# Storing expert results with two transfers per expert instead of six, the column strips named in the destination

## The chip, the cores and the metric

The kernel runs on one core of one Trainium2 chip. The metric is the device time of one execution in microseconds (us), and smaller is better. The median of three runs of the kernel before is 1750.01 us (lowest 1747.65, highest 1751.89).

## The reference, cut to what matters

A two-layer decoder step over 544 tokens (512 of a prompt and 32 of a decoding batch), in 32-bit floats, with model width 1024. Each layer has a mixer (a gated recurrence in layer 0, differential attention in layer 1) and then a mixture of experts. Only the mixture of experts bears on this case: 16 experts of hidden width 256, of which a router picks two for each token.

```
hid = silu(h @ w_gate[e]) * (h @ w_up[e]) * gate        for the 2 chosen experts e of each token
out = sum over the chosen e of hid @ w_down[e]          w_gate, w_up: 1024 x 256, w_down: 256 x 1024
h   = h + out
```

Each expert has 3 MB of weights, and they are read once for each layer: 48 MB a layer.

## The kernel before, in words

Each layer's mixture of experts works on token slots. The tokens are scattered to a table in device memory, `slots_x`. Each expert then loads a block of 96 slots (`CAP` = `WIDE` + `NARROW` = 64 + 32), computes on them, and stores 96 rows of 1024 floats to a second table, `slots_y`. When all experts are done, `combine_block` gathers the rows of `slots_y` back to the tokens with indirect transfers of GpSimd (L1691), and VectorE adds them to the residual (L1714). If an expert has over 96 tokens, the rest goes through an extra loop of blocks (`Fori` up to `MORE`), which these inputs hardly use.

The expert stage is pipelined over the 16 experts, and no planner is in it; the order is written out by hand for each engine. TensorE does, for each expert e: gate and up projections (L1583 for the 64 wide slots, L1588 for the 32 narrow ones), the transposes of the next expert's block (L1560), the down projection of expert e-1 (L1608 wide, L1612 narrow), the transposes of the hidden block (L1596, L1597). ScalarE does, for each e: silu of e (L1457, L1458), half of the copy of the next transposed block (L1450), then `y_store` for e-1. VectorE multiplies by the up projection (L1508), copies the other half (L1502), copies the narrow result of e-1 (`y_narrow`, L1524), and copies the hidden block (L1515, L1517).

To fill the 128 rows of a PSUM bank, the results lie in strips. The wide result has 64 rows; its columns 0 to 511 lie in partitions 0 to 63 and its columns 512 to 1023 in partitions 64 to 127 (2 strips, 2 KB in each partition). The narrow result has 32 rows in 4 strips of 256 columns (1 KB in each partition). `y_store` copies the wide result out of PSUM into `YW` (L1464), and then stores strip by strip: two transfers for the wide strips (L1468), and, after VectorE's copy into `YN`, four for the narrow ones (L1471). All six are issued from ScalarE's own queue. The buffers `YW` and `YN` exist twice (`NB` = 2), so the store of expert e waits for all transfers of expert e-2 (`y_out`), on ScalarE and on VectorE. TensorE's down projection waits for `y_a` and `y_v`, the two copies of the expert before.

The weights and the blocks of slots are loaded from SyncE's queue (L919 gate and up, L925 down, L1415 the block), one queue in the order written. There are five weight slots (`EXPERT_SLOTS`), and a slot is loaded again when TensorE is done with it; so the loads for the last expert are issued when TensorE has finished expert 10. In layer 0 the queue then also prefetches three 2 MB tiles for the next stage (L129), one after each of the gate and up projections 12 to 14. At the end of the stage TensorE waits for all stores (L1632, L1633) before the barrier at the block's end (L1645).

Of the kernel before, what the change touches and what calls it, by code (L numbers as in the profile page):

```python
# [13 lines left out]
P = 128  # L14
# [9 lines left out]
HB = 512  # L24
# [4 lines left out]
WIDE, NARROW = 64, 32  # L29
# [3 lines left out]
SLOTS = (EXPERTS + MORE) * CAP  # L33
SLOTS_X = EXPERTS * TOK
EARLY, EXPERT_SLOTS = 3, 5
NB, STORES = 2, 6
PAGE, PAGES = 128, 16
PAST = PAGE * PAGES
LEVELS = (8, 16, 32, 64, 128)
# [108 lines left out]
def loads_before(n, u):  # L148
    return len(range(u, EXPERTS, n))
# [1228 lines left out]
class Experts:  # L1378
# [65 lines left out]
    def scalar(self, act):  # L1444

        k, nc, half, E, y_out = self.k, self.nc, DC // 2, EXPERTS, self.y_out

        def turn_out(j, u):
            act.wait_ge(self.x_turned, j + 1)
            nc.scalar.activation(self.XT[u][:, half:DC, :], k.ps[1][:, 0:half * CAP].rearrange("p (c n) -> p c n", c=half), ACT.Copy)\  # L1450
                .then_inc(self.xt_a, 1)

        def silu(j, u):
            act.wait_ge(self.gu_done, j + 1)
            if not isinstance(j, int) or j >= NB:
                act.wait_ge(self.h_turned, j - NB + 1)
            nc.scalar.activation(self.SW[u][:, :], k.ps[2][:, 0:P], ACT.Silu).then_inc(self.silu_done, 1)  # L1457
            nc.scalar.activation(self.SN[u][:, :], k.ps[3][:, 0:P], ACT.Silu).then_inc(self.silu_done, 1)  # L1458

        def y_store(j, u, row, stored):  # L1460
            act.wait_ge(self.down_done, j + 1)
            if stored is not None:
                act.wait_ge(y_out[u], stored)
            nc.scalar.activation(self.YW[u][:, :], k.ps[5][:, :], ACT.Copy).then_inc(self.y_a, 1)  # L1464
            act.wait_ge(self.y_a, j + 1)
            rows_at = lambda at, n: self.slots_y[row + at:row + at + n, :] if isinstance(row, int) else self.slots_y[bass.ds(row + at, n), :]
            for n in range(2):
                act.dma_start(rows_at(0, WIDE)[:, n * HB:(n + 1) * HB], self.YW[u][n * WIDE:(n + 1) * WIDE, :]).then_inc(y_out[u], 16)  # L1468
            act.wait_ge(self.y_v, j + 1)
            for n in range(4):  # L1470
                act.dma_start(rows_at(WIDE, NARROW)[:, n * 2 * P:(n + 1) * 2 * P], self.YN[u][n * NARROW:(n + 1) * NARROW, :])\  # L1471
                    .then_inc(y_out[u], 16)

        def store_of(e):
            y_store(e, e % NB, e * CAP, 16 * STORES * (e // NB) if e >= NB else None)

        turn_out(0, 0)
        for e in range(E):
            silu(e, e % NB)
            if e + 1 < E:  # L1480
                turn_out(e + 1, (e + 1) % NB)
            if e:
                store_of(e - 1)
            if e == 1:
                self.routing.exponentials(act)
        store_of(E - 1)
        act.wait_ge(self.routing.blocks_ready, 1)
        more = self.more_blocks(act)
        with act.Fori(0, MORE) as i:
            with act.If(i < more):  # L1490
                turn_out(i + E, 0)
                silu(i + E, 0)
                y_store(i + E, 0, i * CAP + E * CAP, i * (16 * STORES) + 16 * STORES * loads_before(NB, 0))
# [1070 lines left out]
```

## Time and profile before

| | us |
|---|---|
| median of 3 runs | 1750.01 |
| profiled execution, its own time | 1762.13 |
| its span, first to last instruction | 1760.4 |
| TensorE busy | 1365.0 |
| VectorE busy | 756.6 |
| ScalarE busy | 388.4 |
| GpSimd busy | 171.0 |
| bytes moved | 347.56 MB, mean 197 GB/s |

The profile is of one execution, on one core. The two expert stages lie at 583 to 761 us and at 1544 to 1725 us of the span, with the combining after each. Engines are TensorE (PE, and PEld for its weight loads), VectorE (DVE), ScalarE (ACT), GpSimd (POOL) and SyncE (SP); an engine's name with a q is its instruction queue, which issues transfers. The core has 16 DMA engines, and "DMA share" is their mean busy share. The queue q1 holds the transfers that SyncE issues, q10 those that ScalarE issues, q0 those of GpSimd. A DMA packet is one contiguous piece of a transfer, or one 4-byte write to a semaphore that reports an engine's part as done.

### The profile page before, as it was taken

The numbers are of one execution on the slowest core, as the hardware profiler recorded it, in microseconds if no ns is written. First come the engines' busy times: TensorE is split into PE (matmuls) and PEld (weight loads), VectorE is DVE, ScalarE is ACT, GpSimd is POOL, SyncE is SP. The second block draws the span as 40 slices with busy tenths as digits, with TensorE's granted clock in tenths as the row PEclk, the third lists the DMA queues.
The fourth block names the chain that finished last, engine by engine and source line by source line (L and its number), as shares of the span: only waits on it lengthen the run. The fifth ranks groups of instructions, "written<-read, shape, count | busy, mean of one in ns | idle before, by whom it ended". The sixth has DMA issues, their size and how long they took to land. (4 is left out here: it accounts for less than half of the span.)

```text
span 1760.4 us, 29140 instructions
## 1 busy us (share of the span) xinstructions
PE 1365.0 (78%) x11207; PEld 787.7 (45%) x11207; DVE 756.6 (43%) x1922; ACT 388.4 (22%) x1062; POOL 171.0 (10%) x242
## 2 busy tenths in 40 slices
PE   3998989886689898909998755776666678899880
PEld 2445555554456555504444343444434234565440
DVE  4215465546655321142001186777677235521115
ACT  2013333334111111112011033333333211121111
POOL 1002232223101000020000010000000000100002
PEclk9999989998789899958998968888888878999995
DMA  5131333113423899730221169999999871499934
GB/s 195 48 125 57 105 105 105 53 62 110 159 108 114 331 366 356 258 112 19 93 99 48 62 250 376 339 361 355 360 361 369 297 263 55 158 324 349 339 91 159
DMA packets 132156, 347.56 MB, mean 197 GB/s; under 512 B 22012, under 2 KB 51887, under 8 KB 123824
## 3 DMA queue, kind: packets, MB, share of 16 engines
q1 hardware_dynamic: 115652, 315.21, 49.9%
q0 software_dynamic: 4992, 17.83, 2.8%
q10 hardware_dynamic: 11372, 12.62, 2.3%
q8 instruction: 92, 1.51, 0.3%
q14 instruction: 48, 0.39, 0.1%
HBM read 302.09 MB, written 43.52 MB: 196 GB/s over the span
## 5 line engine op out<-in xcount | busy, mean ns | idle before, releaser
L404 PE MATMUL bank<-wring,xT 128*128 128x512 f32 x512 | 236.8, 623 | 24.4 <-ACT gla_fin L527 16.0
L2283 DVE STREAM_TRANSPOSE wring<-wring 128x1024 f32<-128x1024 f32 x128 | 153.6, 1224 | 54.4 <-DMA wring<-cache_k 52.8
L404 PEld LDWEIGHTS bank<-wring,xT 128*128 128x128 f32 x512 | 101.3, 200 | 153.0 <-issue 131.7
L2173 PE MATMUL bank<-wring,sa_q 128*32 128x128 f32 x2048 | 88.6, 345 | 104.2 <-DVE sa_red L2292 96.8
L2173 PEld LDWEIGHTS bank<-wring,sa_q 128*32 128x32 f32 x2048 | 77.7, 140 | 113.1 <-issue 103.6
L1304 PE MATMUL bank<-wring,xT 128*128 128x512 f32 x256 | 120.0, 621 | 0.0
L774 PE MATMUL bank<-xT,wring 128*128 128x512 f32 x256 | 111.9, 595 | 0.0
L682 DVE COPY_PREDICATED gla_att<-level_masks,bank 128x512 f32<-128x512 int32 x48 | 35.1, 731 | 93.3 <-PE bank L794 93.2
L774 PEld LDWEIGHTS bank<-xT,wring 128*128 128x128 f32 x256 | 48.1, 190 | 59.3 <-issue 59.3
L1304 PEld LDWEIGHTS bank<-wring,xT 128*128 128x128 f32 x256 | 49.6, 201 | 55.5 <-issue 55.3
L794 PE MATMUL bank<-gla_qe,gla_ke 128*128 128x128 f32 x384 | 53.3, 297 | 4.7 <-DVE gla_att L682 4.7
L1935 PE MATMUL bank<-attn_q_xT,wring 128*128 128x512 f32 x128 | 55.7, 594 | 0.0
L1841 POOL COPY sa_q<-sa_q_rep 32x64 f32<-32x64 f32 x64 | 16.8, 262 | 380.0 <-PE bank L2173 240.1
L794 PEld LDWEIGHTS bank<-gla_qe,gla_ke 128*128 128x128 f32 x384 | 50.0, 209 | 7.9 <-DVE gla_att L682 7.4
L1508 DVE TENSOR_TENSOR hgrn_g<-hgrn_g,bank 128x128 f32<-128x128 f32 x32 | 7.8, 285 | 84.3 <-ACT hgrn_g L1457 84.3
L560 ACT ACTIVATE gla_diff<-gla_diff 128x512 f32<-128x512 f32 (+1 forms) x48 | 30.3, 632 | 60.6 <-DVE gla_diff L650 51.5
L1508 DVE TENSOR_TENSOR attn_qo<-attn_qo,bank 128x128 f32<-128x128 f32 x32 | 7.8, 284 | 82.9 <-ACT attn_qo L1457 82.9
L329 PE MATMUL bank<-ident,attn_k 128*128 128x128 f32 (+1 forms) x40 | 8.2, 383 | 44.4 <-DVE attn_k L384 43.4
L2207 PE MATMUL bank<-wring,sa_at 128*32 128x512 f32 x256 | 34.2, 656 | 9.5 <-DMA wring<-cache_v 9.5
L2138 PE MATMUL bank<-attn_kT,attn_qo 64*128 64x128 f32 (+3 forms) x128 | 33.6, 609 | 8.8 <-PEq L1912 8.8
L2207 PE MATMUL bank<-xT,sa_at 128*32 128x512 f32 x256 | 35.6, 679 | 5.2 <-DMA xT<-cache_v 5.2
L732 POOL TENSOR_TENSOR gla_ke<-gla_k,gla_diff 128x544 f32<-128x544 f32 x8 | 10.7, 1343 | 297.0 <-ACT gla_diff L555 297.0
(420 smaller groups left out, 2260.4 us busy)
## 6 DMA issues: line engine op xcount, KB each, us to landing
wring<-cache_k SPq DMA_DIRECT2D x128, 512.0 KB, 5.9
wring<-cache_v SPq DMA_DIRECT2D x64, 512.0 KB, 7.7
xT<-cache_v SPq DMA_DIRECT2D x64, 512.0 KB, 6.4
moe_wd<-moe_w_down SPq DMA_DIRECT2D x20, 1024.0 KB, 14.4
wring<-moe_w_gate SPq DMA_DIRECT2D x18, 1024.0 KB, 11.4
wring<-moe_w_up SPq DMA_DIRECT2D x18, 1024.0 KB, 14.9
wring<-a_w_in SPq DMA_DIRECT2D x16, 1024.0 KB, 8.7
moe_wgu<-moe_w_gate SPq DMA_DIRECT2D x14, 1024.0 KB, 10.1
```

Source lines behind the costliest of these rows:

```text
L404: last = nc.tensor.matmul(bank[:, :], xT[:, c, cols(t)], w[:, c, :], start=(c == 0), stop=(c == DC - 1))
L560: nc.scalar.activation(diff[i % 2][:, 0:w], diff[i % 2][:, 0:w], ACT.Exp).then_inc(exp_ready, 1)
L682: nc.vector.copy_predicated(A[:, :, :], bcast(k.levelmask[:, i, :].bitcast(I32), 1, [P, PT, P]), k.ps[3 + i % 2][:, :].rearrange("p (c n) ...
L774: last = nc.tensor.matmul(bank[:, :], lhsT, k.xT[:, c, 0:SEQ], start=(c == 0), stop=(c == DC - 1))
L794: last = nc.tensor.matmul(k.ps[3 + i % 2][:, part], KE[i][:, part], QE[i][:, part], start=True, stop=True)
L1304: last = nc.tensor.matmul(bank[:, :], k.xT[:, c, cols(t)], w[:, c, :], start=(c == 0), stop=(c == DC - 1))
L1841: ch(pool.tensor_copy(self.Q[b % 2][part, :, 2 * c:2 * c + 2, at:at + DEC_T], self.rep[part, 2 * c:2 * c + 2, :, b * DEC_T:(b + 1) * DEC_T ...
L1935: last = nc.tensor.matmul(bank[:, :], w[:, c, (h % 4) * P:(h % 4 + 1) * P], q_xT[:, c, 0:SEQ], start=(c == 0), stop=(c == DC - 1))
L2138: nc.tensor.matmul(P_SCORE[c][:, 0:w], qT[rows_c, h, i * P:(i + 1) * P], kT[rows_c, h, 0:w], start=True, stop=True).then_inc(p_scored, 1)
L2173: last = nc.tensor.matmul(out.rearrange("p (r x) -> p r x", r=GROUP), Q[b % 2][:, h, i, :], keys.K[s % 2][:, :, at:at + QUAD], start=(i == ...
L2207: last = nc.tensor.matmul(VALUE[n][QUAD * r:QUAD * (r + 1), :], AT[:, p, :], keys.V[v_s % 2][:, r, n * HB:(n + 1) * HB], start=(g == 0), s ...
L2283: nc.vector.transpose(page, page).then_inc(keys_turned, 1)
```

## The change

The two stores of the wide strips become one, and the four of the narrow strips become one. The source is now the whole tile of 128 partitions, and the destination is a view of the rows in `slots_y` whose outermost dimension counts the strips: (2, 64, 512) for the wide result and (4, 32, 256) for the narrow one. The same bytes go to the same places in pieces of the same size. `STORES`, by which the waits on `y_out` are counted, goes from 6 to 2.

```diff
-NB, STORES = 2, 6
+NB, STORES = 2, 2
...
             act.wait_ge(self.y_a, j + 1)
             rows_at = lambda at, n: self.slots_y[row + at:row + at + n, :] if isinstance(row, int) else self.slots_y[bass.ds(row + at, n), :]
-            for n in range(2):
-                act.dma_start(rows_at(0, WIDE)[:, n * HB:(n + 1) * HB], self.YW[u][n * WIDE:(n + 1) * WIDE, :]).then_inc(y_out[u], 16)
+            act.dma_start(rows_at(0, WIDE).rearrange("r (n c) -> n r c", n=2), self.YW[u][:, :]).then_inc(y_out[u], 16)
             act.wait_ge(self.y_v, j + 1)
-            for n in range(4):
-                act.dma_start(rows_at(WIDE, NARROW)[:, n * 2 * P:(n + 1) * 2 * P], self.YN[u][n * NARROW:(n + 1) * NARROW, :])\
-                    .then_inc(y_out[u], 16)
+            act.dma_start(rows_at(WIDE, NARROW).rearrange("r (n c) -> n r c", n=4), self.YN[u][:, :]).then_inc(y_out[u], 16)
```

## Rows read from the trace of the kernel before

**Rows 1.** The page: transfers in 40 slices of the span, 44 us each.

```profile
DMA  5131333113423899730221169999999871499934
GB/s 195 48 125 57 105 105 105 53 62 110 159 108 114 331 366 356 258 112 19 93 99 48 62 250 376 339 361 355 360 361 369 297 263 55 158 324 349 339 91 159
```

**Rows 2.** Windows: length, busy us (instructions) of each engine, PEclk, DMA share, GB/s.

```profile
600.00:640.00 40.00, 40.00 (x544) 23.46 (x540) 8.33 (x30) 9.19 (x21) 0.00 (x0) 1.00 1.02 382
640.00:680.00 40.00, 37.35 (x515) 22.44 (x518) 7.17 (x24) 5.85 (x16) 0.00 (x0) 1.00 1.03 359
...
1600.00:1640.00 40.00, 34.64 (x488) 21.07 (x488) 6.44 (x21) 5.31 (x14) 0.00 (x0) 1.00 1.03 339
```

**Rows 3.** Timeline, layer 0, ScalarE (ACT) and its queue over one expert.

```profile
649.25 0.60 ACT L1464 ACTIVATE moe_norm_w<-bank 128x512 f32<-128x512 f32 x1 [2.41 <-PE bank L1612]
649.88 1.30 ACTq L1468 DMA_DIRECT2D slots_y<-moe_norm_w  x2
651.22 2.02 ACTq L1471 DMA_DIRECT2D slots_y<-hgrn_g  x4
655.11 0.28 ACT L1457 ACTIVATE hgrn_g<-bank 128x128 f32<-128x128 f32 x1 [5.26 <-PE bank L1588]
```

**Rows 4.** Timeline, TensorE (PE): starts of four wide gate-up groups, and one wait for a block.

```profile
639.95 3.67 PE L1583 MATMUL bank<-moe_wgu,hgrn_g 128*64 128x256 f32 x32
...
649.48 3.67 PE L1583 MATMUL bank<-wring,hgrn_g 128*64 128x256 f32 x32
...
1659.61 3.67 PE L1583 MATMUL bank<-moe_wgu,attn_qo 128*64 128x256 f32 x32
...
1666.42 0.88 PE L1560 MATMUL bank<-ident,attn_qo 96*128 96x96 f32 x8 [1.25 <-DMA attn_qo<-slots_x]
...
1670.47 3.67 PE L1583 MATMUL bank<-wring,attn_qo 128*64 128x256 f32 x32
```

**Rows 5.** Stores by line: issue durations, ns min/median/max.

```profile
L1468 ACTq DMA_DIRECT2D slots_y<-moe_norm_w x64: 473/540/1628, 602.2 to 1715.2; - x64
L1471 ACTq DMA_DIRECT2D slots_y<-hgrn_g x64: 432/445/1503, 603.4 to 751.8; - x64
```

**Rows 6.** Queues in 600 to 760 us: packets, MB, share of 16 engines' time.

```profile
q1 hardware_dynamic: 10363, 43.33, 76.7%
q10 hardware_dynamic: 5632, 6.30, 12.0%
```

**Rows 7.** Queues in 1560 to 1722 us, same columns.

```profile
q1 hardware_dynamic: 7198, 37.08, 66.6%
q10 hardware_dynamic: 5632, 6.30, 13.3%
```

**Rows 8.** Queues in 0 to 14 us: ScalarE's setup transfers, the last rows their issues.

```profile
q10 hardware_dynamic: 108, 0.03, 1.0%
...
row_weights<-b_lambda_q ACTq DMA_DIRECT2D x2, 0.2 KB
row_weights<-b_lambda_k ACTq DMA_DIRECT2D x2, 0.2 KB
column_weights_by_row<-norm_mix_w ACTq DMA_DIRECT2D x2, 4.0 KB
```

**Rows 9.** Queues in 1001 to 1009 us: nearly only stores to device memory.

```profile
q1 hardware_dynamic: 576, 2.23, 71.4%
issues: line engine op xcount, KB each, median us to landing
v_prompt<-attn_v SPq DMA_DIRECT2D x1, 2048.0 KB, 6.7
```

**Rows 10.** Windows in attention, TensorE idle and then busy; columns as in rows 2.

```profile
1235.00:1240.00 5.00, 0.00 (x0) 0.00 (x0) 0.00 (x0) 0.91 (x6) 0.00 (x0) 0.94 1.02 415
1240.00:1245.00 5.00, 1.95 (x40) 1.98 (x44) 4.54 (x16) 1.52 (x7) 0.00 (x0) 0.50 1.03 414
1245.00:1250.00 5.00, 5.00 (x56) 2.47 (x49) 4.66 (x16) 0.94 (x4) 0.00 (x0) 0.88 0.68 236
```

**Rows 11.** Timeline, end of layer 0's expert stage: last copy, last stores, first gather.

```profile
747.47 0.60 ACT L1464 ACTIVATE moe_norm_w<-bank 128x512 f32<-128x512 f32 x1 [3.34 <-PE bank L1612]
748.10 2.14 ACTq L1468 DMA_DIRECT2D slots_y<-moe_norm_w  x2
750.27 2.01 ACTq L1471 DMA_DIRECT2D slots_y<-hgrn_g  x4
760.60 0.98 POOL L1691 DMA_INDIRECT hgrn_g<-slots_y,moe_slot_i  x1 [180.21 <-PEq L1683]
```

**Rows 12.** Timeline, layer 1: the first gather.

```profile
1725.00 0.99 POOL L1691 DMA_INDIRECT attn_qo<-slots_y,moe_slot_i  x1 [183.56 <-POOLq L1645]
```

## The prediction, made before the changed kernel ran

> **What bounds the kernel now.** I read the page's slices first, to place the two expert stages. Near 580 to 760 us and 1540 to 1725 us the transfers fill most of the time [rows 1]. Inside the stages the windows show two resources full at once: the 16 DMA engines at a share of 1.02 to 1.03, and TensorE at 40.00 of 40 us, then 37.35 and 34.64 [rows 2]. The share can pass 1 because neighbouring packets on one engine overlap slightly; it means full.
>
> The timeline gives the period. Early in layer 0 one gate-up group follows the other by 649.48 - 639.95 = 9.53 us, with TensorE dense. Late in layer 1 it is 1670.47 - 1659.61 = 10.86 us, with TensorE waiting 1.25 us for a block of slots that stands in SyncE's queue behind weights [rows 4]. So TensorE's own work is 9.5 us an expert, and that of each DMA engine nearly the same: the stage has no room for more work on any one DMA engine. That is what I ask of the change.
>
> ScalarE has room. It issues six transfers in 649.88 to 653.24, and the next thing it needs, the end of the narrow gate-up matmuls, comes at 655.1 [rows 3].
>
> **What the change takes away.** Four issues an expert. The medians are 540 and 445 ns [rows 5], so the issues go from 2 x 0.54 + 4 x 0.45 = 2.9 us to about 1.0. Those 1.9 us end in ScalarE's wait for TensorE [rows 3] and are worth nothing; nobody waits for ScalarE there. Were that wait gone, they would be worth 32 x 1.9 = 61 us, but TensorE's end of L1588 sets it, not the issues. At the stage's end the last issues end at 752.3 and the gather starts at 760.6, 8 us that are not spent on issuing [rows 11]; I put nothing down there either, at most 1.9 us a layer.
>
> Semaphore packets go too. The 5632 packets of 16 experts are 352 each: 128 + 128 pieces and 6 x 16 semaphore writes [rows 6]. Those are 4 bytes; a few ns each spread over 16 engines is nothing.
>
> **What it adds: the stores sit on few DMA engines.** How many engines does one transfer use? The setup transfers tell. ScalarE issues 12 there: six of one row (four lambda rows, two gains) and six of 8 rows of 512 B. With 16 semaphore writes each, that would be 54 pieces + 192 = 246 packets. The trace has 108 [rows 8]: 6 x (1 + 1) + 6 x (8 + 8). So a transfer of one row ran on one engine and one of 8 rows on 8, while one of 64 or 32 rows writes 16 semaphores. A transfer is dealt out along its outermost dimension, and the count there limits the engines. The changed destinations have 2 and 4 outermost. In the setup both sides had the same count, so the rows can't say which side rules when they differ (here 128 partitions against 2 or 4); I take the smaller, as pieces of both sides have to pair up. So: the wide store on 2 engines, the narrow one on 4. No row tells which engines; I assume always the same first ones, so that both stores meet there.
>
> The Trainium skill, DMA: Bandwidth & Descriptors, section "Why a DMA increments its semaphore by 16 and not by 1", states it for both sides: the number of engines is the largest up to 16 that divides the outermost counts of source and destination, and they are the lowest-numbered ones. By that rule, the 108 packets agree; which engines they were no run here shows. The Trainium skill, same page, section "Rules for kernel authors", also advises to coalesce many small transfers into a large one, by which two for six would be no loss: its time would be that of the last rival below.
>
> **The cost on one engine.** The two busiest engines get one whole wide strip, 64 x 2 KB, and a narrow strip, 32 x 1 KB: 163,840 B an expert, where each of 16 had 24,576 B. The speed of one engine at stores is bounded from two rows. Undisturbed, 2.23 MB took 0.714 x 8 us x 16 = 91.4 us of engine time: 24.4 GB/s [rows 9], so 6.7 us an expert. Amid loads, 6.30 MB took 0.133 x 162 x 16 = 345 us: 18.3 GB/s [rows 7], so 9.0 us. The other layer's rows give 20.5 GB/s [rows 6]. These two hold with all 16 engines full; with 14 of them half idle the memory is freer. I take 7.5 us, somewhat nearer to the undisturbed one: 120 us a layer.
>
> The loads stay spread over all engines: 0.767 x 160 = 122.7 us on each in layer 0 from 600 us, prefetch included [rows 6], and 0.666 x 162 = 107.9 us in layer 1 from 1560 [rows 7]. Loads ran at 43.33 MB / (122.7 x 16) = 22.1 GB/s per engine there, and at 415 / 16 / 1.02 = 25.4 in attention [rows 10], so with idle neighbours they may shrink by up to 13%, 16 us; I take 6.
>
> So per expert, while loads run, the busy engine has about 9.5 us of loads (the period of 10.86 without 1.3 of stores) and 7.5 of stores, 17 us, against TensorE's 9.5. All loads need that engine's share, so everything goes at its pace while loads run. The place of the stall: `NB` = 2 lets two stores be in flight. ScalarE waits for the store of e-2 ahead of its copy L1464; queued behind on ScalarE are the silu and the copy of the next block; TensorE's down projection waits for that copy, VectorE's `y_narrow` has the same wait with `hidden_out` behind it. With two stores in flight the busy engine always has work, so the pace is its work and no more.
>
> After the last weights have landed, five experts are left with stores alone: 7.5 us of work under TensorE's 9.5, so 2 us idle each, 10 us in layer 1; in layer 0 the prefetch fills most of that, 3 us left. Add 2 us for the last store to land and the barrier.
>
> Layer 0: 117 + 120 + 3 + 2 = 242, so the first gather comes at 842 where it was 760.6 [rows 11]: +81. Layer 1: 102 + 120 + 10 + 2 = 234, so 1794 where it was 1725.0 [rows 12]: +69. Together +150. The profiled execution took 1762.13 us (span 1760.4), 12 above the median of the runs; its successor would have a span near 1910, and the median goes from 1750 to **1900 us**.
>
> Its own range: stores at 6.7 us and loads at full shrink give 107 + 107 + 5 and 92 + 107 + 16, so +58 and +50: 1858. Stores at 9.0 and no shrink give 123 + 144 + 3 and 108 + 144 + 5, so +109 and +92: 1951.
>
> **TensorE's clock** is a side cost that I put at nothing. In attention the granted clock was 0.94 in an idle 5 us, 0.50 (1.2 GHz) in the 5 us after, 0.88 in the next [rows 10]. With 7 us idle in 17 it would fall each period, and if 5 us of work ran at half speed, 2.5 us are lost: 12 us of TensorE in a period of 17, covered. Without the cover it would be 2.5 x 32 = 80 us.
>
> **The rivals.**
>
> Stores on few engines, but cheaper: packets of a store (tile to memory) overlap packets of a load (memory to tile) on one engine, because they use opposite sides of it. For it: shares of 1.03. Against: 1.03 is little, and with stores in the mix the bytes per second fall from 415 [rows 10] to 359 [rows 2]. If half the store work overlapped, a layer gains 60 us back and idles more: 117 + 60 + 5 and 102 + 60 + 31 leave +21 and +28: 1800 us. A first engine that moves on from transfer to transfer would spread the stores and end here or below.
>
> Stores on few engines, and dearer: the two stores in flight don't overlap their starts, so each period adds the copy (0.6), an issue (0.54) and the time from issue to the first piece, 6.7 - 5.7 = 1.0 us [rows 3, 5, 9], 2.1 us x 30 = 64: 1964 us. For it: the engines might take one transfer of ScalarE at a time. Against: 64-row stores were issued before every 0.5 us without a pause [rows 3].
>
> The other side, not slower: the chip deals by the source's 128 partitions, and all stores keep 16 engines. One place decides: whether the smaller outermost count limits the engines. Then the busy engines have 1.2 us of stores an expert as before, the 1.9 us of ScalarE stay hidden, and the time is 1749 us, within 0.2%; a gain beyond 0.2% (3.5 us) needs both stage ends to get shorter by 1.9 us. For it: the same pieces and bytes, sources of 128 rows. Against: 108 packets and not 246 [rows 8].
>
> **How the numbers follow.** My forecast 0.65 (1858 to 1951), cheaper 0.13 (1765 to 1858), dearer 0.12 (1951 to 2060), not slower 0.10. The range of 1790 to 1990 takes the forecast whole, three quarters of the cheaper case and half of the dearer one: 0.8. A measurement of this kernel can't tell a difference under 0.2% from none; of the last case 0.07 is the same and 0.03 faster, and the rest, 0.90, slower.
>
> **What would show it.** In the profile after: q10 at 256 + 2 + 4 = 262 packets an expert, 4192 a stage, instead of 5632; two issues an expert, near 0.5 us each; `slots_y` landing 15 us or more after its issue, from 6.7; gate-up groups about 17 us apart up to expert 11 and 9.5 to 10 us after; ScalarE's L1464 waiting for transfers and not for TensorE; the mean DMA share while loads run down to about 0.63 (9.5 + 1.2 us of work per engine in 17); a granted clock under 1.00. If q10 keeps 16 semaphore writes a transfer (288 packets an expert), the step from the setup's packets is wrong, and with it everything. If packets are 262 but the period is near 11 us, the sum of loads and stores on one engine is wrong.

## The result: 5.5% slower

The changed kernel takes 1854.74 us (median of 4 runs, 1844.67 to 1858.14), the kernel before, on the same chips, 1750.95. The ratio is 1.0546, with a 95% interval of 1.0506 to 1.0586: 89 to 103 us slower, 95 in the middle; the two medians are 104 apart. The forecast was slower, 1900 us, with a range of 1790 to 1990, so side and range hold; the size was 150 us where 95 to 104 came. The time lies 3 us below my likeliest case's own range (1858 to 1951), in the stretch that I had given to the cheaper rival at 0.13.

The profiled execution took 1844.67 us, span 1842.9. Its page shows the expert stages emptier than before, where the slices were full [rows 1]:

```profile
DMA  5133141113616876630131079999998760886624
GB/s 186 46 120 101 54 142 59 50 59 116 220 52 253 311 269 230 241 119 31 57 129 46 25 243 366 360 364 362 361 357 334 270 226 32 327 298 221 256 92 157
```

The windows over the stage (columns as in rows 2) answer to [rows 2]. TensorE is busy for 27 to 32 of 40 us where it was for 35 to 40; the DMA share is 0.72 to 0.83 instead of 1.02; and the granted clock is no longer 1.00.

```profile
600.00:640.00 40.00, 32.28 (x412) 18.79 (x408) 6.18 (x23) 7.27 (x16) 0.00 (x0) 0.91 0.83 301
640.00:680.00 40.00, 27.48 (x365) 17.12 (x365) 4.45 (x15) 3.56 (x9) 0.00 (x0) 0.83 0.72 269
...
1620.00:1660.00 40.00, 27.16 (x354) 15.90 (x344) 3.62 (x12) 2.96 (x8) 0.00 (x0) 0.87 0.80 288
```

One short window in that stage tells most of it:

```profile
631.00:637.00 6.00, 6.00 (x100) 4.48 (x98) 0.82 (x3) 0.60 (x1) 0.00 (x0) 0.91 0.13 53
```

A share of 0.13 is 2 of 16, and 53 GB/s are 26.5 for each of two engines. What they move is stores and, at first, load pieces (columns as in rows 6):

```profile
q10 hardware_dynamic: 109, 0.20, 8.8%
q1 hardware_dynamic: 32, 0.11, 4.7%
```

So two engines still work through stores and their part of the last loads, while the other 14 have nothing to do.

The queues, over 600 to 815 us and over 1604.6 to 1808 us, the same parts of the two stages as [rows 6, 7]:

```profile
q1 hardware_dynamic: 10369, 43.38, 55.4%
q10 hardware_dynamic: 4192, 6.29, 8.0%
```

```profile
q1 hardware_dynamic: 7196, 37.06, 50.1%
q10 hardware_dynamic: 4192, 6.29, 8.9%
```

The same bytes, and 4192 packets a stage where 5632 were: 16 x (256 pieces + 2 + 4 semaphore writes). So the wide store ran on two engines and the narrow one on four. What the issues (the ACTq rows, in which ScalarE hands a transfer to the DMA engines) do was not forecast. By line (ns min/median/max of one):

```profile
L1467 ACTq DMA_DIRECT2D slots_y<-moe_norm_w x32: 540/547/5788, 602.5 to 1794.6; - x32
L1469 ACTq DMA_DIRECT2D slots_y<-hgrn_g x16: 632/6338/14946, 603.2 to 801.2; - x16
L1469 ACTq DMA_DIRECT2D slots_y<-attn_qo x16: 558/3116/16265, 1608.0 to 1795.2; - x16
```

The issue of the narrow store takes up to 16 us, where one took 0.45 [rows 5]. The timeline of ScalarE over one expert, which answers to [rows 3], shows where that lands:

```profile
640.86 5.79 ACTq L1467 DMA_DIRECT2D slots_y<-moe_norm_w  x1
646.69 14.30 ACTq L1469 DMA_DIRECT2D slots_y<-hgrn_g  x1
661.09 0.28 ACT L1457 ACTIVATE hgrn_g<-bank 128x128 f32<-128x128 f32 x1 [20.26 <-issue]
...
664.43 0.60 ACT L1464 ACTIVATE moe_norm_w<-bank 128x512 f32<-128x512 f32 x1 [2.51 <-DMA slots_y<-hgrn_g]
```

And TensorE over the same stretch:

```profile
648.34 1.07 PE L1609 MATMUL bank<-xT,hgrn_g 128*32 128x256 f32 x16
661.94 0.47 PE L1593 MATMUL bank<-ident,hgrn_g 128*128 128x128 f32 x1 [12.52 <-DVE hgrn_g L1505]
```

ScalarE stands in the issue; that its queue on the busy engines is full then is what the stores by themselves show further down. Silu (L1457) comes after, then VectorE's product (L1505), then the transpose (L1593). The waits over layer 0's stage put it in totals: us in total, times, longest.

```profile
ACT hgrn_g L1457 <- issue: 107.1, 9, 20.3
...
PE bank L1593 <- DVE hgrn_g L1505: 42.3, 8, 12.5
ACT moe_norm_w L1464 <- DMA slots_y<-hgrn_g: 37.4, 12, 5.9
```

So the backlog of the stores is felt at two places: in ScalarE's issue, and in the wait for the buffer at L1464. The trace alone doesn't say which is the cause and which would only move, and that is what the experiments ask.

Where the time went: the wide gate-up matmuls of layer 0 begin at 583.0 (before 582.8) and its gather at 814.2 (before 760.6), +53; in layer 1 from 1588.4 to 1807.8, where it was 1543.8 to 1725.0, +38. The sum is 91, and the stretch between the stages came out 9 us shorter in this execution (774.2 against 783.2). In a kernel below that isn't slower (two stores on all engines) it was 777.0, so this stretch varies by itself.

The packets' records of this run say what the busiest engines did in that time. From 600 us to the gather at 814.2, at least two engines are moving pieces in 212.0 of the 214.2 us, and more than eight in only 121.0; in layer 1, from 1604.6 to 1807.8, in 199.3 and in 103.6 of 203.2. If the two are the same all the time, they have hardly an idle moment, wherever the other engines feel it.

### The profile page after: what moved, and what is told of

Same layout as the page of the kernel before. It is cut to its first block and busy times, and to the rows that moved or that the text cites. A ratio compares the mean times of both kernels' runs of the same rounds, so it can differ in the third digit from the quotient of the medians.

```text
span 1842.9 us, 29012 instructions
## 1 busy us (share of the span) xinstructions
PE 1374.6 (75%) x11207; PEld 798.2 (43%) x11207; DVE 755.6 (41%) x1922; ACT 387.2 (21%) x1062; POOL 171.9 (9%) x242
## 5 line engine op out<-in xcount | busy, mean ns | idle before, releaser
L404 PE MATMUL bank<-wring,xT 128*128 128x512 f32 x512 | 238.3, 627 | 24.4 <-ACT gla_fin L527 16.1
L1505 DVE TENSOR_TENSOR hgrn_g<-hgrn_g,bank 128x128 f32<-128x128 f32 x32 | 7.8, 284 | 141.0 <-ACT hgrn_g L1457 141.0
L1505 DVE TENSOR_TENSOR attn_qo<-attn_qo,bank 128x128 f32<-128x128 f32 x32 | 7.8, 284 | 133.4 <-ACT attn_qo L1457 133.4
L1580 PE MATMUL bank<-wring,hgrn_g 128*64 128x256 f32 x288 | 40.0, 440 | 0.7 <-DVE hgrn_g L1499 0.7
L2395 ACT ACTIVATE pa_s<-pa_s,pa_stat 128x128 f32<-128x128 f32 (+3 forms) x64 | 35.2, 554 | 19.0 <-DVE pa_stat L2264 19.0
L736 POOL TENSOR_TENSOR gla_ke<-gla_k,gla_diff 128x256 f32<-128x256 f32 x40 | 34.9, 872 | 42.3 <-ACT gla_diff L560 42.3
```

Of the source, the lines that this page charges most:

```text
L404: last = nc.tensor.matmul(bank[:, :], xT[:, c, cols(t)], w[:, c, :], start=(c == 0), stop=(c == DC - 1))
L736: nc.gpsimd.tensor_tensor(blocks(KE[j][:, :], size)[:, :, lo], blocks(kk[:, 0:SEQ], size)[:, :, lo], blocks(diff[j % 2][:, 0:SEQ], size)[: ...
L1580: nc.tensor.matmul(out, self.XT[u][:, c, 0:WIDE], moe.WGU[s][:, :, c, n * P:(n + 1) * P], start=(c == 0), stop=(c == DC - 1))
L2395: nc.scalar.activation(PS[n % NS][:, c, 0:w], PS[n % NS][:, c, 0:w], ACT.Exp, bias=st[n % NS][:, 2 + c:3 + c], accum_out=st[n % NS][:, 4 + ...
```

## The experiments

Three theories of how the loss comes about. A: it is work, the sum of loads and stores on the two engines that carry the merged stores. B: it is ScalarE, held in the issue. C: it is the turns, in which a store's small pieces wait behind 8 KB pieces of weights. Against all three stands a fourth: two large stores cost something by themselves, however many engines they use.

**Stores after the kernel's end, by themselves.** Added to the kernel before; each call is a first row, a count of rows, a number of strips, a source, and whether to wait. Four (2, 64, 512) with a wait after the last follow where the lines are left out:

```diff
+            one(0, 64, 1, wide[0:64, :], False)
+            one(64, 64, 1, wide[64:128, :], True)
+            one(128, 64, 2, wide, True)
+            one(192, 32, 4, narrow, True)
+            one(224, 64, 2, wide, False)
+            one(288, 32, 4, narrow, True)
+            one(320, 64, 2, wide, False)
+            one(384, 64, 2, wide, True)
...
```

> The kernel before, with stores of the same shapes issued after its end, one group after the other, with a wait between groups: two of 64 rows x 512 columns; one of (2, 64, 512); one of (4, 32, 256); a (2, 64, 512) with a (4, 32, 256) behind it; two (2, 64, 512); four (2, 64, 512). If the merged wide store runs on two engines, 64 pieces of 0.08 us make it land in 6 to 7.5 us, against 2 to 2.5 for the pair of 64 rows, at a DMA share of 0.125. If narrow and wide share their engines, the pair takes 1.4 us more than the wide one alone. If the first engine is always the same, two wide ones take 11 to 12.5 us and four 21 to 23; if it moved on, 6 to 8 for both. Added to the span: about 60 us.

The timeline of ScalarE's queue, each row an issue; with a wait between groups, the next start is about the landing of the group before:

```profile
1755.86 1.16 ACTq L2484 DMA_DIRECT2D slots_y<-h  x2
...
1758.79 1.09 ACTq L2484 DMA_DIRECT2D slots_y<-h  x1
...
1766.67 0.60 ACTq L2484 DMA_DIRECT2D slots_y<-h  x1
...
1770.01 0.55 ACTq L2484 DMA_DIRECT2D slots_y<-h  x1
...
1779.17 0.55 ACTq L2484 DMA_DIRECT2D slots_y<-h  x1
...
1792.25 0.52 ACTq L2484 DMA_DIRECT2D slots_y<-h  x1
1792.81 4.49 ACTq L2484 DMA_DIRECT2D slots_y<-h  x2
1797.32 4.80 ACTq L2484 DMA_DIRECT2D slots_y<-h  x1
```

The two halves as two stores: 2.9 us. The same bytes as one store: 7.9 us. The merged narrow one: 3.3. Wide and narrow: 9.2, so 1.3 more than the wide one alone; the narrow one stands behind it on the same engines. Two wide ones: 13.1, so 5.2 more. They share their engines too, and the first engine doesn't move on. (The pair, the wide one and the two wide ones are each about half a microsecond longer than I had written.) During a merged store the windows show two engines of 16:

```profile
1781.00:1791.00 10.00, 0.00 (x0) 0.00 (x0) 0.00 (x0) 0.00 (x0) 0.00 (x0) 0.50 0.13 46
```

This gives the work of one expert's stores on a busy engine without any load beside: 5.2 + 1.3 = 6.5 us. And the third and fourth of four wide stores in a row, with no weights anywhere, are held 3.9 and 4.8 us in their issue: the queue's room on one engine ends, by this, somewhat above two such stores (2 x 64 pieces).

**One part of the change alone.** The wide stores merged, four narrow ones:

```diff
+            act.dma_start(rows_at(0, WIDE).rearrange("r (n c) -> n r c", n=2), self.YW[u][:, :]).then_inc(y_out[u], 16)
             act.wait_ge(self.y_v, j + 1)
             for n in range(4):
```

> Only the two wide stores are merged, the four narrow ones stay. Theory A (the pace is the work of the two engines that carry the merged stores): 64 pieces of 2 KB at 0.08 us and a sixteenth of the narrow store make 5.6 us of stores an expert on them instead of 7.1, so about 40 to 50 us of the 95 to 104 lost are back: 1795 to 1815 us. Theory B (ScalarE is held in the issue of the narrow store, which finds the queue full, and silu waits behind it): the queue then holds 64 + 4 x 2 pieces a store instead of 96, ScalarE is held for much less, and the time is near that before, under 1780 us.

Measured: 1833.74 us, ratio 1.043 (1.0381 to 1.048). Most of the loss is still there, but that doesn't refuse theory B, because ScalarE was not freed: the issues of the narrow stores take up to 17.5 us, and silu waits for them nearly as long as in the changed kernel (107.1 us in layer 0).

```profile
ACT hgrn_g L1457 <- issue: 99.8, 8, 21.0
```

Theory A's number was too hopeful. With the durations measured above, a busy engine has 5.2 us of the wide store and eight narrow pieces of 0.043 us, so it is spared 6.5 - 5.5 = 1.0 us an expert, 31 us in all, against 20 measured (1.0546 less 1.043 of 1755), the two intervals together holding some 11 us each way.

The narrow stores merged, two wide ones:

> Only the four narrow stores are merged, the two wide ones stay. Theory A: the four engines get 32 x 0.043 + 8 x 0.08 = 2.0 us of stores an expert instead of 1.0, so 1.0 us more for some 11 experts of a layer: 15 to 25 us slower than before. Theory B: 40 pieces a store fill no queue, so no change, within 0.2%.

Measured: 1759.78 us, ratio 1.0017 (0.9974 to 1.0059): no difference that can be told, where A expected 15 us at least. A as I had priced it, expert by expert, counts a small addition too high. One reading, which no run tests: from 600 us to the gather at some 761 in layer 0 these four engines have 101 to 123 us of loads, by the fastest pieces and by [rows 6], and 16 x 2.0 = 32 us of stores; that fits into the 161 us, if the loads may lag for a while, for which there are five weight slots. Two engines with 104 us of stores don't fit, whatever may lag.

**The same stores from another queue.** SyncE issues the narrow ones:

```diff
+        def store_narrow(e):
+            sp.wait_ge(self.y_v, e + 1)
+            rows = self.slots_y[e * CAP + WIDE:(e + 1) * CAP, :]
+            sp.dma_start(rows.rearrange("r (n c) -> n r c", n=4), self.YN[e % NB][:, :]).then_inc(y_out[e % NB], 16)
...
                 moe.load_down(sp, (e - 1) % NW, e - 1 + NW)
+            if e:
+                store_narrow(e - 1)
```

> Both stores merged as in the change, but SyncE issues the narrow one of the 16 experts, after the down projection's load, so ScalarE isn't held in it. Theory A: the same work on the same two engines, so the time of the change, 1845 to 1860 us. Theory B: ScalarE is free, most of the 95 to 104 us is back, if the loads that now stand behind the narrow store on SyncE's queue don't become late: under 1800 us.

Measured: 1856.89 us, ratio 1.0563 (1.0513 to 1.0612), the time of the change. ScalarE's issues are short again, and so are SyncE's (ns min/median/max):

```profile
L1475 ACTq DMA_DIRECT2D slots_y<-moe_norm_w x32: 522/522/1322, 599.5 to 1806.1; - x32
L1420 SPq DMA_DIRECT2D slots_y<-hgrn_g x16: 537/554/3077, 599.3 to 792.0; - x16
```

ScalarE isn't held in an issue any more, and nothing is won. But the loads did become late, which theory B had made its condition: TensorE, which never waits for a block of slots in the changed kernel, now waits for blocks in both layers (L1566, matmuls and weight loads together), and they land 21.5 us after their issue, where it was 11.4 and 12.1 in the changed kernel.

```profile
  DMA hgrn_g<-slots_x: 77.2, 18
  DMA attn_qo<-slots_x: 76.8, 18
```

So the wait moved from ScalarE's issue to the blocks of slots, and the time is the same. By itself this run doesn't refuse theory B. With the packets' records of the changed kernel it speaks strongly against it: the two busiest engines had hardly a free moment, so there was little that a freer ScalarE could have won.

GpSimd issues both:

> Both stores merged as in the change, but GpSimd issues them, which has nothing else to do in the stage. If its transfers use the same two and four engines each time, theory A gives the time of the change, 1845 to 1860, and theory B under 1780. If GpSimd's transfers take turns over the engines, the stores spread out over the stage and both theories give a time near before, at most 20 us above it; the share of DMA and the number of semaphore packets tell which.

Measured: 1778.05 us, ratio 1.0117 (1.0074 to 1.0161): about 20 us above the kernel before, and 75 under the change. A window over the last expert's stores, past the loads, shows why:

```profile
1728.00:1730.00 2.00, 0.00 (x0) 0.00 (x0) 0.00 (x0) 0.00 (x0) 0.00 (x0) 0.50 0.52 102
```

The share is 0.52, and 102 GB/s is twice what two engines moved in the window above; the same pair of stores from ScalarE's queue, with nothing beside it, reached a share of 0.23 in 2 us at most. GpSimd's transfers of the same shapes are spread over more engines. I can't say more of how they are dealt out.

**The loads taken away.** In both kernels:

```diff
-            if e + NW < E:
-                sp.wait_ge(self.gu_done, e + 1)
-                moe.load_gate_up(sp, e % NW, e + NW)
-            if 0 <= e - 1 and e - 1 + NW < E:
-                sp.wait_ge(self.down_done, e)
-                moe.load_down(sp, (e - 1) % NW, e - 1 + NW)
```

> The kernel before, without the loads of expert weights beyond the first five (experts 5 to 15 compute with the weights of experts 0 to 4). Both theories: the DMA engines are nearly empty, TensorE's 9.53 us an expert set the pace; a little faster than before, by the waits for blocks of slots that stood behind weights: 8 to 15 us.

Measured: 1732.95 us, ratio to the kernel before 0.9868 (0.9841 to 0.9895).

> The changed kernel, with the same loads left out. Theory A: 7.1 us of stores an expert alone on the two busy engines are less than TensorE's 9.53, so the time is that of the other kernel without loads, within 5 us. If the cost lay in the merged stores themselves (their issue, their landing time of some 8 us, the wait for a free buffer), some of the 95 to 104 us would stay.

Measured: 1743.13 us, ratio 0.9919 (0.9889 to 0.9949). The two differ by about 10 us and not by under 5, so merged stores aren't quite free alone; but of 95 us only 10 are left. In the profiled executions, from the first store to the first gather, layer 0 took 758.2 - 602.4 = 155.8 against 751.3 - 601.2 = 150.1 us and layer 1 1705.5 - 1555.7 = 149.8 against 1694.0 - 1546.7 = 147.3. Layer 0, where most of the difference is, still has the prefetch; there the longest issue of a narrow store was 6.9 us against 1.8 in layer 1. Both kernels give wrong results, with the same number of matmuls as the others (11207).

**Two stores on all engines.** The experiment that separates the merging from the few engines:

```diff
-            act.dma_start(rows_at(0, WIDE).rearrange("r (n c) -> n r c", n=2), self.YW[u][:, :]).then_inc(y_out[u], 16)
+            act.dma_start(rows_at(0, WIDE).rearrange("r (n c) -> (r n) c", n=2), self.YW[u][:, :]).then_inc(y_out[u], 16)
```

and the narrow one likewise.

> Two stores an expert as in the change, pieces of the same sizes in the same 96 rows, but the destination's outermost dimension counts row and strip together, (128, 512) and (128, 256), so the results land permuted within the rows (the output uses them so). If the loss comes from the few engines, all 16 are used again: q10 at 288 packets an expert, and the time is that before, within 0.3%, perhaps 1 to 4 us faster by the issues saved at the two stage ends. If two large stores in place of six small ones cost something by themselves, a part of the 95 to 104 us stays.

Measured: 1758.21 us, ratio 0.9998 (0.9972 to 1.0023). The queue's packets, over the whole span, are 9324 = 108 of the setup + 32 x (256 + 2 x 16):

```profile
q10 hardware_dynamic: 9324, 12.61, 2.0%
```

The pieces land in other places of the same 96 rows, so the results are wrong; the number of matmuls is unchanged (11207). The same amount of bytes in pieces of the same sizes by the same two issues costs nothing that can be told when the outermost count is 128, and 5.5% when it is 2 and 4. That the few engines are the cause is shown by this. It also shows what the change could have won: nothing beyond 0.3%.

**Smaller pieces of weights.** Gate and up weights in pieces of 2 KB (`max_dma_last_dim=2048` on their load):

> The kernel before, with the gate and up weights loaded in pieces of 2 KB instead of 8 KB. The control for the next run. An engine moves 2 KB in 0.080 and 8 KB in 0.306 us, so the loads' work grows by 5% or less: 0 to 8 us slower than before.

> The changed kernel with the same smaller pieces. An engine takes a piece of each queue in turn, so beside 2 KB pieces a store advances by 0.080 in 0.160 us instead of in 0.386. Theory A (the sum of the work on the busiest engines counts, not whose turn it is): 1845 to 1875 us, the loss against its control stays 85 to 105. Theory C (the stores starve behind large load pieces, and their landing time holds up the loop through the two buffers): the loss against the control falls to half or less, under 50 us.

Measured: the control 1771.34 us, ratio 1.0066 (1.0033 to 1.0098); with two stores 1850.23 us, ratio 1.0508 (1.0468 to 1.0549). The loss against the control is 79 us or 4.4%, where 5.5% were, a little under A's 85 and far above C's 50. Theory C is refused; turns may account for some 15 us of the loss at most. That an engine does take turns, the packets' records of the changed kernel show: the 2 KB pieces of a store start 0.386 us apart on their engine beside 8 KB pieces of loads, 0.080 + 0.306, and 0.235 beside 4 KB pieces. One wide store, issued at 640.9 us, needed 18.3 us for its 64 pieces in this way, where 5.2 do alone. It also shows that a store piece and a load piece on one engine don't overlap.

**A version better than both.** As a DMA engine takes pieces of its queues in turn, a block of slots need not stand behind 3 MB of weights. ScalarE's queue can load it:

```diff
                 turn_out(e + 1, (e + 1) % NB)
+            if e + 1 + NB < E:
+                j = e + 1 + NB
+                act.dma_start(self.X[j % NB][0:CAP, :], self.slots_x[j * TOK:j * TOK + CAP, :]).then_inc(self.x_in[j % NB], 16)
```

> The kernel before, with its six stores, but the blocks of slots from expert 3 on are loaded from ScalarE's queue instead of SyncE's, where they stood behind 3 MB of weights. As an engine takes one piece from each queue in turn, a block then lands in 3 to 6 us instead of 12 to 16, and the waits of TensorE for blocks go, some 9 us in layer 1 and 3 in layer 0: 5 to 12 us faster than before, under theory A, which needs pieces of two queues to take turns. If an engine served its queues in the order of issue, nothing would change.

Measured: 1738.41 us, ratio 0.9886 (0.9858 to 0.9913), 15 to 25 us faster than the kernel before. TensorE's waits for blocks (L1560) had been 24.8 and 16.1 us, matmuls and weight loads together; all that is left of them, over both layers:

```profile
  DMA hgrn_g<-slots_x: 1.4, 2
```

A block now lands in 9.3 us from its issue, from 12.1 and 15.0; I had expected 3 to 6. The gain was underrated: from the stage's first wide gate-up matmul (the line of [rows 4]) to the first gather, layer 0 took 748.4 - 581.6 = 166.8 us instead of 177.8, and layer 1 1700.6 - 1531.7 = 168.9 instead of 181.2. Two things changed at once, the queue and the moment of the issue, which no longer stands behind SyncE's waits for weight slots; what each is worth was not separated.

## Why the prediction was right in side and too high in size

**The bound** held for a change of this size, though not as sharply as I wrote it. I had said that there is no room for more work on any one DMA engine; 1.0 us more an expert on four engines, with the narrow stores merged alone, cost nothing that can be told (0.9974 to 1.0059). The kernels without loads show the other half: with the DMA engines nearly empty, the same stores lose a tenth of it.

**What was taken away** was worth nothing, as forecast. Two stores on all 16 engines have the same saved issues and fewer semaphore packets, and the time is that before to 0.3%.

**The number of engines** held: 4192 packets a stage, as written down, and a share of 0.13 during a merged store. I had left open which side rules when the outermost counts differ (128 against 2). The smaller does; the 7.9 us of one merged store against 2.9 for its halves show it alone. The Trainium skill, DMA: Bandwidth & Descriptors, section "Why a DMA increments its semaphore by 16 and not by 1", has the largest count up to 16 that divides both; 2 and 4 engines agree. That both stores meet on the same engines, which I had only assumed, is shown by the 1.3 us that the narrow one adds behind the wide one. The advice of the Trainium skill, same page, section "Rules for kernel authors", to coalesce small transfers did not decide here: the two stores on 16 engines ran as fast as the six.

**The terms of the sum** were too large, all three, and that is the miss. From 600 us to the gather I forecast 242 us in layer 0 and had 214.2; in layer 1, 234 and had 203.2.

- Stores: forecast 7.5 us an expert on a busy engine, measured alone 5.2 + 1.3 = 6.5. It is even a little under my lower bound of 6.7. That is 16 us a layer.
- Loads: forecast 117 and 102 us. On the mean engine they took 0.554 x 215 = 119 and 0.501 x 203.4 = 102 us, with no shrink at all. On the two busy engines there was less room: with 16 x 6.5 = 104 us of stores, and at least two engines moving in 212.0 and 199.3 us, some 108 and 95 us are left for loads, 9 and 7 less than forecast. An 8 KB piece beside a store took 0.306 us, 26.8 GB/s, at which all loads of an engine would take 43.38 MB / 16 / 26.8 = 101 and 37.06 MB / 16 / 26.8 = 86 us; so the two engines came near that speed without keeping it throughout.
- Idle time of the busy engines: forecast 3 + 2 and 10 + 2 us, measured about 2 and 4. I had let the stores of the last five experts run under TensorE's pace; the busy engines were so far behind by then that they worked nearly without a gap to the gather.

This split rests on the two moving engines being the same ones throughout, which the stores by themselves show for stores alone.

The period of the first eleven experts, from the starts of L1464, is (747.37 - 601.85) / 10 = 14.6 us in layer 0, where 17 was forecast; 221 KB of loads at 26.8 GB/s and 6.5 of stores make 14.8.

**The place of the stall** was half right. L1464 waits for transfers, 37.4 us in layer 0. But I wrote that the issues would stay near 0.5 us, and against the dearer rival that 64-row stores had been issued without a pause. Those put 4 pieces on an engine, not 64. The larger part of the wait is in the issue. It changed nothing in the sum: with the narrow stores on SyncE's queue ScalarE isn't held, the wait shows at the blocks of slots, and the time is the same.

**The clock** fell as said, to 0.83 to 0.91 in the windows of the stage, and I had put its cost at nothing. For the same 2072 matmuls a layer, TensorE was busy for 169.2 and 163.9 us over the two stages, where it had been for 156.3 and 156.5, 20 us more together. It was idle for another 62 and 55 us there, and the two DMA engines were hardly ever idle, so those 20 us were most likely covered; no run tested it.

**The rivals.** Not slower: refused by the packets. Dearer, two starts that don't overlap (1964): refused by the size. Cheaper, through overlap of a store with a load on one engine (1800): refused by the pieces, 0.386 us for a store piece and a load piece where 0.080 + 0.306 is the sum without overlap. The time fell where I had put this rival, but not for its reason. So the stated range held partly by luck: it reached below 1858 for the sake of a mechanism that wasn't at work. The bounds of my own case had also left out the 2 us a layer for the last landing and the barrier, and the lower one took 16 us of shrink off layer 1, where 13% of 108 are 14; put right, they would be 1864 and 1955, and the measured time is outside either way. The sum of the cheaper rival left out the same 2 us a layer.

## What to carry to other kernels

Before folding strips into a destination's outermost dimension, look at its count: a transfer written with 2 or 4 there ran on 2 or 4 DMA engines when ScalarE or SyncE issued it, though the source had 128 partitions, and the number of semaphore packets in the trace tells how many it was. Where transfers bound a stage, add up the work of the busiest single DMA engine over the stage, not the mean, and take the time of its pieces from a place where they run by themselves: 6.5 us an expert here, where shares amid loads had led to 7.5. Fewer issues on an engine that isn't the bound were worth nothing; a small load that is waited for did better on a queue that isn't full of bulk loads, which gave 1.1% here.

## What the runs showed of the hardware that I had not expected

An issue on ScalarE's queue can be held for long when few DMA engines have to take many pieces. With stores of 64 pieces to an engine and nothing else running, the third in a row was held 3.9 us and the fourth 4.8; in the kernel, up to 16.3 us. ScalarE's next computation stands behind it. The same shapes issued from GpSimd were not confined to so few engines: a share of 0.52 over 2 us against 0.23 at most.
